# The three pieces of the first activation tile as DRAM tensors of their own

## What was changed

Tile 0 of the staged activations is no longer part of the DRAM tensor x. Its columns 0 to 263, 264 to 647 and 648 to 1039 are three input tensors of 128 rows each, made by the host with the same contents, and each piece's transfer reads one whole tensor instead of a column range of rows that are 4160 bytes apart. x holds the other 7 tiles. The buffers in SBUF, the order of the issues and every wait are the same.

```diff
+FIRST_PARTS = [(0, FIRST), (FIRST, SECOND), (SECOND, STAGE)]
...
-    in_x, in_wv = given("x", [KT, P, STAGE]), given("wv", [KT, P, DA])
+    in_x, in_wv = given("x", [KT - 1, P, STAGE]), given("wv", [KT, P, DA])
+    in_first = [given(f"x_first{i}", [P, e - a]) for i, (a, e) in enumerate(FIRST_PARTS)]
...
-                sy.dma_start(stage[0][:, 0:FIRST], in_x[0, :, 0:FIRST]).then_inc(first_in, 16)
-                sy.dma_start(stage[0][:, FIRST:SECOND], in_x[0, :, FIRST:SECOND]).then_inc(second_in, 16)
-                sy.dma_start(stage[0][:, SECOND:STAGE], in_x[0, :, SECOND:STAGE]).then_inc(stage_in[0], 16)
+                sy.dma_start(stage[0][:, 0:FIRST], in_first[0]).then_inc(first_in, 16)
+                sy.dma_start(stage[0][:, FIRST:SECOND], in_first[1]).then_inc(second_in, 16)
+                sy.dma_start(stage[0][:, SECOND:STAGE], in_first[2]).then_inc(stage_in[0], 16)
...
-                    sy.dma_start(stage[s][:, :], in_x[k]).then_inc(stage_in[s], 16)
+                    sy.dma_start(stage[s][:, :], in_x[k - 1]).then_inc(stage_in[s], 16)
...
+        staged = np.concatenate([norm, x_all], axis=2)
...
+            **{f"x_first{i}": arr(staged[0][:, a:e]) for i, (a, e) in enumerate(FIRST_PARTS)},
...
-            "x": np.concatenate([norm, x_all], axis=2), "wv": arr(wv),
+            "x": arr(staged[1:]), "wv": arr(wv),
```

## The computation

```python
h = rmsnorm(x, norm1_w)
proj = h @ w_in
b_g, c_g, u, q, k, v, gate_conv, gate_att = jnp.split(proj, SPLIT_POINTS, axis=-1)
cu = c_g * u
conv = sum(conv_w[j] * cu_full[:, j:j + L] for j in range(CONV_WIDTH))
y_conv = (b_g * conv) @ w_proj_conv
o = sb_prompt(q, k, v, att_bias)          # or sb_sample, over the paged cache
merged = jax.nn.sigmoid(gate_conv) * y_conv + jax.nn.sigmoid(gate_att) * (o @ w_proj_attn)
x = x + merged @ w_out
f = rmsnorm(x, norm2_w) @ w_up
x = x + jnp.square(jax.nn.relu(f)) @ w_down
```

## The kernel as it stood

| what | value |
|---|---|
| time, median of 3 runs | 349.56 us (349.51 to 349.71) |
| the profiled execution, its own time | 349.55 us |
| span of its slowest core (core 4) | 348.0 us |
| spans of the 8 cores | 347.2 to 348.0 us |
| mean granted TensorE clock of a core | 0.994 to 0.998 |
| PE busy | 339.6 us, 98% |
| DVE, ACT, POOL busy | 45%, 33%, 15% |
| DMA moved | 74.07 MB, mean 213 GB/s |

### One profiled run, no edit

The page is one execution under the profiler, slowest core; times in us unless marked ns, Lnnn a source line. Parts: engine busy times, 40 slices in busy tenths (PEclk is TensorE's granted clock), DMA queues, the critical chain, the costliest instruction groups (busy, mean ns, idle before and its releaser), DMA issues.

```text
span 348.0 us, 7156 instructions; the slowest of 8 cores (347.2 to 348.0 us)
## 1 busy us (share of the span) xinstructions
PE 339.6 (98%) x2694; PEld 322.6 (93%) x2694; DVE 154.9 (45%) x269; ACT 115.5 (33%) x215; POOL 51.4 (15%) x63
## 2 busy tenths in 40 slices
PE   8999999999999999999999999999999999999992
PEld 7788877999999999799999999999999999999992
DVE  1899796534435938876771241142333320000001
ACT  3454454202516775365653503211111100010001
POOL 2256613112202535000000001200000000010000
PEclk9999999999999999999999999999999999999997
DMA  7898506422149899999779999999999999700001
GB/s 160 248 276 238 182 3 175 130 58 63 38 121 243 228 281 294 341 298 338 221 208 287 317 311 343 315 341 334 339 331 306 288 290 276 220 4 0 2 0 64
DMA packets 13665, 74.07 MB, mean 213 GB/s; under 512 B 1960, under 2 KB 2360, under 8 KB 6464
## 3 DMA queue, kind: packets, MB, share of 16 engines
q1 hardware_dynamic: 11808, 68.32, 65.1%
q0 software_dynamic: 1536, 4.77, 4.5%
q10 hardware_dynamic: 288, 0.54, 0.4%
HBM read 72.49 MB, written 1.12 MB: 212 GB/s over the span
## 4 chain that ended last, share of the span: by engine, by line
PE 94%; DMA 2%; ACT 1%; SPq 0%; issue 0%; DVE 0%; DVEq 0%; ACTq 0%
PE ps L591 56%; PE ps L685 13%; PE ps L598 11%; PE ps L839 4%; PE ps L755 2%; DMA stage<-x 2%; PE ps L793 2%; PE ps L721 2%; PE ps L775 1%; PE ps L804 1%; PE ps L733 1%; PE ps L657 1%; ACT xh L898 0%; DVE y_t L1330 0%; PE ps L699 0%
## 5 line engine op out<-in xcount | busy, mean ns | idle before, releaser
L591 PE MATMUL ps<-hm,ring 128*128 128x136 f32 (+1 forms) x512 | 64.2, 280 | 0.0
L591 PEld LDWEIGHTS ps<-hm,ring 128*128 128x128 f32 x512 | 62.0, 189 | 1.4 <-issue 0.7
L591 PE MATMUL ps<-f,ring 128*128 128x136 f32 x512 | 59.6, 279 | 0.0
L591 PE MATMUL ps<-x1w,ring 128*128 128x136 f32 x512 | 59.6, 279 | 0.0
L591 PEld LDWEIGHTS ps<-x1w,ring 128*128 128x128 f32 x512 | 59.5, 190 | 0.0
L591 PEld LDWEIGHTS ps<-f,ring 128*128 128x128 f32 x512 | 59.5, 190 | 0.0
L685 PE MATMUL ps<-xh,wkh 128*128 128x344 f32 x96 | 31.1, 324 | 0.0
L685 PE MATMUL ps<-xl,wkh 128*128 128x344 f32 x96 | 30.7, 319 | 0.0
L685 PE MATMUL ps<-xh,wkl 128*128 128x344 f32 x96 | 30.7, 319 | 0.0
L1326 DVE TENSOR_TENSOR x<-ps,x 128x136 f32<-128x136 f32 x8 | 2.4, 300 | 56.2 <-PE ps L591 56.2
L1055 ACT ACTIVATE rt<-ps 128x136 f32<-128x136 f32 x32 | 9.1, 285 | 49.8 <-PE ps L591 49.8
(11 more groups left out here) (156 smaller groups left out, 450.3 us busy)
## 6 DMA issues: line engine op xcount, KB each, us to landing
ring<-w SPq DMA_DIRECT2D x56, 1024.0 KB, 10.7
stage<-x SPq DMA_DIRECT2D x7, 520.0 KB, 6.7
wk_raw<-wk SPq DMA_DIRECT2D x4, 512.0 KB, 9.6
wv_raw<-wv SPq DMA_DIRECT2D x7, 256.0 KB, 6.3
xm_t<-xm SPq DMA_DIRECT2D x1, 552.0 KB, 7.4
cap_t<-cap SPq DMA_DIRECT2D x1, 512.0 KB, 11.2
k<-kown POOLq DMA_DIRECT2D x1, 272.0 KB, 10.0
y<-y_t ACTq DMA_DIRECT2D x1, 272.0 KB, 2.3
```

The lines of the kernel that those rows point to most:

```text
L591: ins = pe.matmul(acc(e, 0, width), ring[s][:, c * D + k * P:c * D + (k + 1) * P], xs(k), start=first and k == 0, stop=last and k == KT - 1)
```

## Forecast, written ahead of the run

The prediction took the kernel to be TensorE-bound almost everywhere, with loads setting the pace only in the first few microseconds. It summed 349.56 - 0.06 = 349.5 us, no measurable change, with a range of 348.9 to 350.2 us.

## Measured

New time over old: 1.0025, so close to no change.

The kernel became slower: 350.61 us median (12 runs, 349.9 to 352.0) against 349.65 us (12 runs, 349.41 to 349.97), a ratio of 1.0025 with a 95% interval of 1.0013 to 1.0037. Timed twice more beside the kernel before, the change gave 1.0040 [1.0025, 1.0054] and 1.0041 [1.0023, 1.0059]. Executions in which a die was disturbed are left out of the ranges of single times in this text. The time not only rose, it also spread: in the first comparison single runs of the kernel before lay within 0.6 us, those of the change within 2.1 us. That spread is not the change's alone: on another chip 26 of 29 runs of the kernel before lay between 349.49 and 350.21 us, and three at 350.88, 351.21 and 351.27 us.

A forecast was written before the change was run, and what follows sets the result against it.

The forecast's parts named there:

- The bottleneck: Whole kernel: TensorE bounds it, PE busy in 98% of the span; the second activation tile is on the starting chain, the pieces not.
- Packets: Loads of tile 0's three pieces: each already goes as one packet a partition, of 1,056, 1,536 or 1,568 bytes, and stays so.
- Unbroken pieces: First loads from HBM: no sign that contiguous reads matter; 256 KB contiguous landed in 4.2 us, 132 KB strided in 3.9 us.
- The argument that a piece that lands sooner frees little time for TensorE: Start of TensorE: a whole microsecond saved on the pieces gives back about 0.2 us, at most 0.5 us.
- the term for the second tile's landing: Second activation tile's load, on the starting chain: under way for 7.96 us; the expected time included no later landing.
- The sum, 349.56 - 0.06 = 349.5 us: Whole kernel: expected time of 349.5 us, no measurable change; chance 0.73 for within 0.2%.
- a rival: Second activation tile: new addresses or packet order land it 1 us later, nearly all reaching the end, 350.5 us; chance 0.14 for slower.
- A margin of 0.2 us on the chain: Between the second activation tile and TensorE: 0.2 us or less; TensorE waited for its rounding at most 0.2 us, once.

## Afterwards

### Why the prediction was wrong

**What was measured, and its cause.** The change made the kernel 0.25% slower (350.61 against 349.65 us; 0.40% and 0.41% when timed again). The loss is paid at one point: the second activation tile, the first whole one behind the three pieces, lands later on some cores, TensorE waits for ScalarE's rounding of it, and as the kernel is TensorE-bound from there on, the slowest core's delay is the kernel's. The number that shows it: with the tensors of the change kept and only this tile issued one place earlier in the queue, ahead of the second tile of wv, the kernel took 1.0007 [0.9996, 1.0017] of the time of the kernel before, and the same reordering alone gave the kernel before 1.0003 [0.9993, 1.0014]. The change itself was not timed on the chip of the first of these two; on the three chips where it was, it lost 0.25 to 0.41%. What brings the loss about is the layout of the DRAM tensors and not the shape of the reads: with the three new tensors but the tensor x left at eight tiles (one of them unread) the kernel took 349.83 us against 349.75 us, ratio 0.9999 [0.9990, 1.0008].

**The bottleneck: right.** The prediction said that TensorE bounds the kernel, that the pieces are not on the chain and that the second tile is. The chain after says the same, with the tile under way for 8.58 us instead of 7.96 us on core 4.

**Packets: right.** It said that each piece goes as 128 packets, one a partition, before and after. The packet records of the change have 128 each of 1056, 1536 and 1568 bytes.

**Unbroken pieces: nearly right.** It said that unbroken reads do not matter. Pieces packed one after the other inside the unchanged x gave 1.0008 [0.9999, 1.0017]. Reading the pieces from three tensors of their own, with x left whole, gave 0.9999 [0.9990, 1.0008]. The argument that a piece that lands sooner frees little time for TensorE was not put to the test. On core 4 of the change's profile the first piece landed in 3.0 us instead of 3.9 us, but over eight cores it was in at 4.5 us of the span before and at 4.5 to 4.7 us with the change.

**The step that failed** is the term for the second tile's landing. The sum, 349.56 - 0.06 = 349.5 us, put nothing for it; the measured time rose by 0.96 us. As a rival the prediction did name it, that new addresses could let this tile land 1 us later and bring 350.5 us, but gave it a chance of 0.14, with a range that ended at 350.2 us. It took the landing on one core in one execution, 7.96 us under way, for the landing. But the tile's landing varies between cores and executions, and the metric is the worst of eight cores. That the rival's figure lies 0.1 us from the measured median is partly luck: no general delay of 1 us was measured (the tile's last record came at 10.6 us on average over the eight cores before, and at 10.8 to 11.1 us in the three profiles of the change), but a few late cores. In nine traces together (three of the change, one of the kernel before and five of variants that keep the order of issues), the 57 cores that began rounding the tile before 11.0 us had spans of 347.7 us on average; 9 cores between 11.0 and 11.5 us had 348.1 us; three between 11.5 and 12 us 348.5 us; and three beyond 12 us had 348.9, 349.1 and 351.2 us. All six beyond 11.5 us are among the 24 cores of the change, none among the other 48. Two of those variants, which were slower or undecided in their timed runs, were profiled in one of their quickest executions each (349.63 and 349.47 us), so those 48 say nothing of what made these two slower. Over the timed runs 22 to 31% of the change's core spans exceeded 348.5 us, against 1 to 2% for the kernel before on two of the chips. A mean over all cores and runs rose by only 0.3 to 0.5 us (347.8 to 348.2 or 348.3); the rest of the loss is the longer tail. A margin of 0.2 us on the chain, of the very size that the prediction read off, was the sign that the tail had nothing to absorb it.

**What makes one draw bad.** In the worst core that a profile of the change caught, with a span of 351.2 us, the tile landed at 12.7 us. The transfer leaves 16 completion records: fifteen were in by 11.35 us, the last came at 12.69 us, 1.34 us behind. On the two other cores of the change that began the rounding beyond 12 us the last record came 1.91 and 1.67 us behind the fifteenth, on the other 69 cores of the nine traces at most 1.04 us. So in the worst draws one part of the transfer in sixteen is late, and not the whole. A few packets at the start take very long: the longest in the first 7 us of that core's loads took 1.82 us for 1568 bytes, where 66 ns is common. It belongs to the third piece, and that such packets are what holds up the late part isn't shown. The Trainium skill, in "DMA: Bandwidth & Descriptors", section "Queues, rings and completion order", says that one copy is split across up to 16 rings, one on each DMA engine; by that rule a single delayed engine delays the whole tile, and the trace agrees with its single late record, 1.34 us behind the others. The same page, in "Latency and other measured facts", gives 0.2 us for an HBM access on average and 2 us at high load, and the 1.82 us packet is of that order.

**What TensorE's clock adds.** After 2.07 us in which that core ran no matmul, the granted clock fell from 1.00 to 0.50, which is 1.2 instead of 2.4 GHz, and had come back to a mean of 0.98 between 18 and 20 us. In the 3.93 us behind the wait TensorE did 11 matmuls, where the kernel before does 19. About half of what that core lost, 8 matmuls of 17, is lost after its wait has ended. A wait of 1.3 us (core 7 of the change's first profile) left no such mark: the core's mean clock was 0.998.

**What stays open.** Which address relation makes the draws worse is not settled. The place of the tiles inside x is not it alone: with tile 0 stored last in an x of full size the ratio was 1.0003 [0.9994, 1.0012]. Tile 0 in a tensor of its own and an x of seven tiles, read with the old stride, cost 1.0018 [1.0009, 1.0027], so cutting x does harm without any unbroken read; but the whole change, on the same chip, cost 1.0040 [1.0025, 1.0054], and what fills the gap was not isolated. Three new tensors with the seven tiles at the start of an x of full size gave 1.0018 [1.0000, 1.0037], which decides nothing; with the unread tile ahead of the seven it was 0.9999 [0.9990, 1.0008], so an unread tile is shown to help only in its old place. That the places of the tensors in memory, among them those of the other cores, are behind it is argued and not shown, as no trace tells a physical address. Stalled packets are not more frequent: 87 packets took over 1 us in the first 7 us of loads over the eight cores before, and 77, 86 and 88 in the three profiles of the change. Why a tile comes late more often with the change, though these packets are no more frequent, is not known.

### What to carry to other kernels

Where a first load gates the bottleneck engine with a few tenths of a microsecond to spare, any edit to the DRAM tensors, even one that leaves every transfer's bytes and packets alone, can cost a few tenths of a per cent, as the 0.25 to 0.41% here: read the same landing on all cores and in several profiles, and compare the slowest cores, not one core's row. If a transfer on the chain and one with slack leave the same queue at the same time, issue the critical one first; here that brought the changed layout to 1.0007 [0.9996, 1.0017] of the kernel before, though it gained nothing in the old layout (1.0003) and single runs near 351 us remained in both. To learn whether a layout edit or the reads that it allows moved the time, change one at a time: an unread tile left at the head of x was enough to undo the loss (0.9999).

### What the hardware showed that was not expected

The end of a 520 KB transfer can rest on one of its 16 completion records: on the three latest cores fifteen were in by 10.18, 10.44 and 11.35 us, and the last at 12.09, 12.11 and 12.69 us. And one idle stretch of 2.07 us on TensorE was followed by 3.93 us at a mean clock of 0.58, in which 8 of 19 matmuls were lost, so that this wait cost 3.5 us, 1.7 times itself.
